# The third up chunk of each MLP in seven products instead of eight

### Which function is being tuned?

```python
def rmsnorm(x, gain): ...
def sq_relu_mlp(xn, w_up, w_down):
    return jnp.square(jax.nn.relu(xn @ w_up)) @ w_down      # w_up 1024 x 4096, w_down 4096 x 1024
...
x = x + jnp.einsum("bsf,fd->bsd", f, w_2[l])                # MLP of the first block
h = h + sq_relu_mlp(rmsnorm(h, mlp_norm[l]), mlp_w_up[l], mlp_w_down[l])   # twice in the second
```

### What does the change do?

The condition `seven` takes v = 2 in as well, so three more chunks (one in each MLP) are computed in seven products. The high part of this chunk's weights is split in two pieces (`split_hi_three`). On VectorE the first weight sum of chunk 2 is issued ahead of `finish(0)`, the other two behind the third and fourth sums of the activations; the last two `sums_low` are issued one step earlier, between `t_low` of chunk 2 and `t_make` of chunk 3. On ScalarE `sums_hi` of the last two blocks moves from step 2 to the end of step 1, behind `t_high` of chunk 2, and `f_high(0)` comes behind it. The wait for the norm's logarithm (PSUM bank 7) moves from the first weight sum to the second.

```diff
 def seven(n, v):
-    return v % 8 < 4 and v >= 3
+    return v % 8 < 4 and v >= 2
@@ sum_act (ScalarE, ahead of each MLP)
-                split_hi(FIRST[m] + 2, 0)
+                split_hi_three(m, 2)
                 rest_act(act, n)
@@ mlp_act (ScalarE)
                 for v in range(1, 29):
-                    if (n, v + 1) in SEVEN:
-                        split_hi_three(n, v + 1)
-                        t_high(n, v + 1, 0)
-                    elif v > 1:
-                        split_hi(c + v + 1, (v + 1) % 2)
                     if v == 1:
                         sums_hi(n, range(2))
-                    if v == 2:
-                        sums_hi(n, range(2, 4))
+                    elif (n, v + 1) in SEVEN:
+                        split_hi_three(n, v + 1)
+                    else:
+                        split_hi(c + v + 1, (v + 1) % 2)
+                    if (n, v + 1) in SEVEN:
+                        t_high(n, v + 1, 0)
                     if (n, v) in SEVEN:
                         keep_part(n, v, 0)
                     if (n, v + 1) in SEVEN:
...
                     if (n, v) in SEVEN:
                         keep_part(n, v, 1)
                         keep_part(n, v, 2)
+                    if v == 1:
+                        sums_hi(n, range(2, 4))
                     if (v - 1) % 8 < 4:
                         f_high(n, v - 1)
@@ t_make (VectorE)
                 if which == 0:
                     dve.wait_ge(raw_in[s], 16 * (c - s) + 32)
-                    if v == 3:
-                        dve.wait_ge(*at("n_" + n, "ln", 1))
-                        if n == "mlp2":
-                            dve.wait_ge(s_("row_root"), 1)
...
                 elif which == 1:
+                    if v == 2:
+                        dve.wait_ge(*at("n_" + n, "ln", 1))
+                        if n == "mlp2":
+                            dve.wait_ge(s_("row_root"), 1)
@@ mlp_dve (VectorE)
                 for j in range(2):
                     sums(n, j)
+                t_make(n, 2, 0)
                 for v in range(1, 29):
                     finish(v - 1)
                     if v == 1:
                         sums_low(n, 0)
                         sums_low(n, 1)
                         sums(n, 2)
                         sums(n, 3)
+                        t_make(n, 2, 1)
+                        t_make(n, 2, 2)
                     if v % 8 == 4:
                         f_low(n, v - 1)
                     if (n, v + 1) in SEVEN:
                         for which in range(3):
                             t_low(n, v + 1, which)
+                    if v == 1:
+                        sums_low(n, 2)
+                        sums_low(n, 3)
                     if (n, v + 2) in SEVEN:
                         for which in range(3):
                             t_make(n, v + 2, which)
-                    if v == 2:
-                        sums_low(n, 2)
-                        sums_low(n, 3)
```

### What does the profiler show before the change?

The page is one execution under the profiler, slowest core; times in us unless marked ns, Lnnn a source line. Parts: engine busy times, 40 slices in busy tenths (PEclk is TensorE's granted clock), DMA queues, the critical chain, the costliest instruction groups (busy, mean ns, idle before and its releaser), DMA issues.

```text
span 2185.3 us, 30303 instructions
## 1 busy us (share of the span) xinstructions
PE 2168.1 (99%) x11542; PEld 1831.3 (84%) x11542; DVE 1458.3 (67%) x1980; ACT 998.5 (46%) x1364; POOL 939.0 (43%) x263
## 2 busy tenths in 40 slices
PE   8999999999999999999999999999999999999998
PEld 6888887787898897888887898898788888898897
DVE  6999998667556468878777565467666514566462
ACT  5353554524343344665655342344566524342343
POOL 3444445544553554333133553554411244553552
PEclk9999999999999999999999999999999999999999
DMA  6233332422223333222213323233322233233331
GB/s 200 96 106 106 106 110 88 140 96 96 97 97 99 110 101 107 58 78 58 58 58 97 97 97 97 97 107 89 102 53 58 68 88 97 97 97 97 98 113 71
DMA packets 230851, 206.67 MB, mean 95 GB/s; under 512 B 13904, under 2 KB 220368, under 8 KB 230480
## 3 DMA queue, kind: packets, MB, share of 16 engines
q1 hardware_dynamic: 227328, 199.36, 29.4%
q10 hardware_dynamic: 3408, 5.70, 0.7%
HBM read 194.02 MB, written 4.19 MB: 91 GB/s over the span
## 4 chain that ended last, share of the span: by engine, by line
PE 92%; issue 4%; POOL 2%; ACT 1%; DVE 1%; DMA 0%; POOLq 0%; SPq 0%; ACTq 0%; DVEq 0%
PE ps L2027 15%; PE ps L2029 15%; PE ps L2028 15%; PE ps L2260 6%; PE ps L2258 6%; PE ps L2259 6%; PE ps L2060 5%; PE ps L2061 5%; PE ps L2062 5%; PE ps L2387 2%; POOL w_lo L647 2%; PE ps L2594 2%; PE ps L2555 2%; PE ps L2583 1%; PE ps L2690 1%
## 5 line engine op out<-in xcount | busy, mean ns | idle before, releaser
L647 POOL TENSOR_TENSOR w_lo<-raw,w_hi 128x2048 fp32r<-128x2048 f32 x145 | 692.3, 4774 | 949.2 <-ACT w_hi L697 938.8
L697 ACT ACTIVATE w_hi<-raw 128x2048 fp32r<-128x2048 f32 x144 | 275.8, 1915 | 533.4 <-PE ps L2029 357.4
L2027 PE MATMUL ps<-FH,w_hi 128*128 128x512 f32 x528 | 208.6, 395 | 0.0
L2028 PE MATMUL ps<-FL,w_hi 128*128 128x512 f32 x528 | 208.6, 395 | 0.0
L2029 PE MATMUL ps<-FH,w_lo 128*128 128x512 f32 x528 | 208.6, 395 | 0.0
L2027 PE MATMUL ps<-XH,w_hi 128*128 128x512 f32 x512 | 203.5, 397 | 0.0
L2029 PE MATMUL ps<-XH,w_lo 128*128 128x512 f32 x512 | 202.3, 395 | 0.0
L2028 PE MATMUL ps<-XL,w_hi 128*128 128x512 f32 x512 | 202.2, 395 | 0.0
L660 POOL TENSOR_TENSOR w_lo<-raw,w_hi 128x1024 fp32r<-128x1024 f32 x39 | 107.9, 2766 | 198.2 <-ACT w_hi L891 198.2
L1604 DVE TENSOR_TENSOR ps<-ps,rst 128x1024 f32<-128x1024 f32 (+1 forms) x52 | 55.5, 1066 | 173.4 <-PE ps L2029 124.1
L1340 DVE SCALAR_TENSOR_TENSOR ps<-UP,vec,ps 128x512 f32<-128x512 f32 x224 | 148.6, 743 | 0.0
(11 more groups left out here) (435 smaller groups left out, 5888.1 us busy)
## 6 DMA issues: line engine op xcount, KB each, us to landing
raw<-in_w SPq DMA_DIRECT2D x64, 512.0 KB, 4.3
raw<-in_mlp_w_up SPq DMA_DIRECT2D x64, 512.0 KB, 4.4
raw<-in_mlp_w_down SPq DMA_DIRECT2D x64, 512.0 KB, 4.3
raw<-in_w_in SPq DMA_DIRECT2D x56, 512.0 KB, 4.6
raw<-in_mla_w_o SPq DMA_DIRECT2D x16, 512.0 KB, 5.1
raw<-in_w_b_out SPq DMA_DIRECT2D x16, 384.0 KB, 4.0
raw<-in_w_a_out SPq DMA_DIRECT2D x8, 512.0 KB, 4.5
raw<-in_w_o SPq DMA_DIRECT2D x8, 512.0 KB, 4.0
```

Source lines behind the costliest of these rows:

```text
L647: pool.tensor_tensor(w_lo[:, s], raw[:, s], w_hi[:, s].bitcast(F32), ALU.subtract)\
L697: act.activation(w_hi[:, s], raw[:, s], ACT.Copy).then_inc(hi_done, 1)
L2027: pe.matmul(dst, his[k], xh[k], start=start and k == 0, stop=False)
L2028: pe.matmul(dst, his[k], xl[k], start=False, stop=False)
```

### How long did it take before?

| | us |
|---|---|
| median of 3 runs | 2187.16 (2186.94 to 2187.41) |
| the profiled execution: time | 2187.14 |
| the profiled execution: span | 2185.3 |
| TensorE matmul busy | 2168.1 (99%) |
| VectorE busy | 1458.3 (67%) |
| ScalarE busy | 998.5 (46%) |
| GpSimd busy | 939.0 (43%) |

### Faster or slower?

Change in run time: +0.94%.

The changed kernel takes 2207.72 us (median of 6 runs, 2206.87 to 2208.49) against 2187.32 us: a ratio of 1.0094, 95% interval 1.0084 to 1.0104. It is 20.4 us slower, where 7.5 us were forecast.

A forecast was written before the change was run, and what follows sets the result against it. The prediction took TensorE to bound the kernel (2168.1 of 2185.3 us). The third chunk would end 2.5 us later in each MLP, 3 x 2.5 = 7.5 us, giving 2194.7 us, range 2186.0 to 2199.0.

The forecast's parts named there:

- The saving: Third chunk of the first MLP, 11.20 us, falls to the fourth's 9.94: at most 1.26 us per MLP, 3.8 in three.
- The late start: Third chunk starts about a microsecond late, near 542.3 us, after VectorE's chain and GpSimd's last split.
- VectorE's chain there: Before the third chunk: two low parts, two sums, two half-size weight differences, from about 535.4 to near 541.2 us.
- The queue that sets the end: ScalarE's third-chunk save, behind the fourth chunk's rounding, ends near 551.1 us; TensorE idles from 548.0; chunk ends 2.5 us later.
- The length of the fourth chunk's differences: Three weight differences on VectorE take 2.6 us and end at about 549.7 us.
- short wait for the second save: After the idle time in the third chunk, TensorE waits briefly for the second copy; the chunk ends near 555.5 us.
- The other side: The added chains hide under the second chunk, saving the whole 3.8 us: 2183.4 us; chance of faster 0.04.

### Why the prediction had the right mechanism and too small a size

**The saving: right.** The forecast was that the third chunk falls from 11.20 us to the 9.94 us that the fourth already took, 1.26 us per MLP. With the saves moved ahead the third chunk ran in 10.0 us, so the saving is there; it is small beside what was lost.

**The late start: right.** The forecast put the third chunk's start about a microsecond late, behind GpSimd's last split. The gap between the two chunks' matmuls was 1.10 us instead of 0.23: 0.87 us. (The forecast's own terms for VectorE's chain there add up to 541.6 us, not the 541.2 it named; 541.27 was measured.) The chain behind it was right too: the last low sum was forecast to end near 547.1 us, and VectorE went on to the fourth chunk's differences at 546.96.

**The queue that sets the end: right, and the main cause.** The forecast named it: in ScalarE's queue the save of the third chunk's first partial product stands behind the rounding of the fourth chunk's weight differences, for which VectorE comes late. TensorE stood still there for 4.84, 4.84 and 4.79 us in the three MLPs, 14.5 us of the 20.4. With the three saves moved ahead of that rounding, and nothing else changed, the idle stretch was gone and the kernel took 2200.1 us; with two splits of GpSimd also held back behind VectorE's squares it took 2191.5, against 2187.35 before and 2207.7 as changed. So the order of the work, not its amount, made 16.2 of the 20.4 us.

**The length of the fourth chunk's differences: wrong, the first mis-sized term.** The forecast gave the three differences 2.6 us on VectorE, 1.2 us for the first, so that the save would end near 551.1 us. They took 4.9 us (546.96 to 551.9), and the save ended at 553.3. The first of them, which reads both its operands from SBUF, the working memory (the other two read one from PSUM, where the matmuls write), took 3.42 us instead of 1.22, standing still until a GpSimd operation ended. With that GpSimd operation made to wait, the difference took 1.23 us, TensorE's wait fell from 4.84 to 2.65 us, and the kernel to 2199.0 us. The row that sized it in the kernel before had started at 543.13 us, 0.45 us ahead of a GpSimd operation, and was not held. It was not the usual row. All 39 of these differences in the kernel before, then the next one of them and GpSimd beside it:

```profile
L1546 DVE TENSOR_TENSOR ps<-raw 128x1024 f32<-128x1024 f32 x39 | 99.1, 2541 | 0.0
587.88 5.28 DVE L1546 TENSOR_TENSOR ps<-raw 128x1024 f32<-128x1024 f32 x1
587.46 4.60 POOL L647 TENSOR_TENSOR w_lo<-raw,w_hi 128x2048 fp32r<-128x2048 f32 x1 [6.59 <-ACT w_hi L697]
```

The mean was 2.54 us; only the three fourth chunks had 1.22, and the other 36 took 1.53 to 5.28 us. The same sign stood in the stretch that the forecast was read from: two low sums that need 1.2 us each took 5.50 us beside two GpSimd operations of 4.64 and 2.48 us.

```profile
535.44 5.50 DVE L1532 TENSOR_TENSOR BL<-SUM,BH 128x1024 fp32r<-128x1024 f32 x2 [2.69 <-ACT BH L883]
```

```profile
531.87 4.64 POOL L647 TENSOR_TENSOR w_lo<-raw,w_hi 128x2048 fp32r<-128x2048 f32 x1 [6.57 <-ACT w_hi L697]
537.38 2.48 POOL L670 TENSOR_TENSOR FL<-tmp,FH 128x1024 fp32r<-128x1024 f32 x1 [0.87 <-ACT FH L923]
543.58 3.04 POOL L660 TENSOR_TENSOR w_lo<-raw,w_hi 128x1024 fp32r<-128x1024 f32 x1 [3.73 <-ACT w_hi L891]
```

**The clock: missing from the sum.** No term stood for what idle time does to TensorE itself. Behind the 4.8 us the granted clock was 0.51, its lower level of 1.2 GHz, and the next matmuls started every 0.214 us instead of 0.118: from 553.45 to 558.01 us there are 21 such steps, 4.56 us instead of 2.5, so 2.1 us per MLP. The forecast's short wait for the second save did not appear: that save ended at 554.78 us, and the sixth product, which needs it, began at the lower clock only at 556.15.

**The sum, in the first MLP.** 0.87 (late start) + 5.00 (the gap of 5.12 us, less the usual step of 0.12) + 2.10 (lower clock) - 1.26 (saved) = 6.71 us; the stretch up to the first down chunk grew by 6.77, and by 7.08 and 6.80 in the other two, 20.7 us in all. The forecast's own steps (a start at 542.3 us, 0.6 late; 3.1 idle; 0.1 for the second save; 1.26 saved) come to the 2.5 us that it told: the idle was 1.9 us too small and the clock was missing with 2.1, and there lies the miss.

**The other side.** That all chains hide under the second chunk (2183.4 us) did not come about. Even in the best order run here the third chunk started 0.87 us late and the fourth waited 1.7 us for VectorE's relu of the second chunk: 2.6 us against the 1.26 saved, which fits the 4.1 us by which that kernel was still slower than before. In that kernel the first difference still took 3.43 us ahead of the relu that the fourth chunk waits for. Holding GpSimd back there as well was not tried, and by an estimate it is not enough: in the kernel with that hold alone, GpSimd's last split for the fourth chunk, which this chunk needs, ended at 554.37 us, and the third chunk, begun at 542.77 us, would have ended near 552.8 in its 10.0 us. Whether another order gets below the time before was not tried.

### What carries over to other kernels?

When a step is moved one chunk earlier, go down each in-order queue and ask of every instruction what stands ahead of it and what that waits for; a copy of 0.4 us behind a foreign wait cost 14.5 us here. Price an operation on VectorE with two operands in SBUF by what GpSimd does at that moment, not by its best row (1.22 us here, where the mean was 2.54), and remember that shifting the order makes new pairs meet. A wait of TensorE costs more than its length when the clock falls behind it: 4.84 us became about 7.

### What did the runs show of the hardware that was not expected?

In these traces VectorE's operations with two operands in SBUF and GpSimd's operations do not share time: the one that comes second stands still until the other has ended, and its standing still is recorded as busy time (VectorE 1494.1 us with the saves ahead, 1468.2 with the squares also put ahead of the splits, for the same work). The weight difference took 3.42 us beside GpSimd and 1.23 us without it; the square of a relu tile took 5.55 us behind a 4.63 us split and 1.23 us ahead of it. The next difference, with one operand in PSUM, took its usual 0.70 us (550.48) in the middle of a GpSimd operation (549.24 to 552.57). GpSimd waits in its turn: that operation took 3.33 us, and 2.38 us where no such VectorE operation lay beside it. The Trainium skill ("SBUF — State Buffer", section "SBUF: two separate sides") says that VectorE and GpSimd have one pair of SBUF ports in common, an exclusive lock which whoever starts first keeps for the whole instruction, and that a VectorE operation with two SBUF inputs needs it against a GpSimd operation that reads SBUF; the traces agree, with the numbers above.

TensorE's clock fell to its lower level behind idle stretches as short as 2.65 us (granted 0.65 on average over the next 4.2 us, in the run with the GpSimd operation held back, in all three MLPs), where the first matmuls after the wait came 0.21 us apart. Behind the idle stretches of about 2.2 us in the run with the saves ahead it fell in the first MLP (0.70 over the next 5.7 us) and not in the other two (1.00).
